# Masks of the second block's attention scores as products on 64-row tiles

## The chip, the cores and the metric

The kernel runs on one core of a Trainium2 chip. The metric is device microseconds of that core, as the median of several executions; the profile is one further execution taken by the hardware profiler. TensorE (PE) multiplies a stationary operand (the weights, up to 128 rows by 128 columns, loaded by its own instruction, PEld in the profile) with a moving operand of up to 512 columns; DVE is VectorE, ACT ScalarE, POOL GpSimd, SP SyncE (which issues the DMAs here).

## The reference

Two transformer blocks on one sequence of 512 tokens with 1024 features, in float32. The first block (grouped-query attention beside a gated delta rule) is not touched here. The second block has two layers, each an attention mixer followed by a SwiGLU network. What matters are the masks of the two mixers:

```python
# layer 0: stick-breaking attention, 16 heads of 64
z = q_blk @ k.T * 64**-0.5
earlier = key_pos < q_pos                      # strictly earlier keys only
log_keep = where(earlier, log_sigmoid(-z), 0)
weight = where(earlier, exp(log_sigmoid(z) + cumsum_from_the_right(log_keep) - log_keep), 0)
out = weight @ v

# layer 1: differential attention, 8 heads, two score maps of 64 features each
visible = key_pos // 64 <= q_pos // 64         # chunks of 64
a = softmax(where(visible, q1 @ k1.T, -1e30)) - lam * softmax(where(visible, q2 @ k2.T, -1e30))
out = a @ v
```

## The kernel before, in words

Everything is one program for all engines: `arrange` writes a list of steps, and each engine's function (`sync`, `tensor`, `vector`, ...) walks the same list and issues its part of each step, with semaphores between the engines. The order comes from a planner: an `Order` object keeps a clock for each engine, `add` moves these clocks by the costs given with a step, and generators ("lanes") put their next step into the list when the clocks say that its inputs are due. So a step's planned cost does not change what the step does, but it can move other steps before or after it.

The bulk of TensorE's work are weight products: every 128x128 block of weights is split into a high and a low part (ACT makes the high part, DVE the low one), and each block costs three products with 512 moving columns (steps `mul`). The attentions' small steps are laid between these products.

First attention of block 2 (`stick_front`, `stick_back`): 8 pairs of heads, m = 0 to 7, and 4 blocks of 128 keys, kb = 0 to 3, that is 32 steps `st_z`. One such step multiplies, for each of the two heads of a pair, a 64-row slice of k with a 64-row slice of q (rows 0 to 63 and rows 64 to 127, so the two products lie on different halves of the array), n = 512, 384, 256 or 128 columns wide by kb, into two PSUM banks. These are float32 products, each issued as two passes. Then the diagonal 128x128 block of each bank gets -1e30 added at and above the diagonal, by a product of a 128x128 identity with a 128x128 mask, both of type float32r: two products of 128 rows and 128 columns per step. ACT then reads both banks (`st_e`), and the later products (`st_w`, `st_t`, `st_o`) follow.

Second attention (`score_lane`): 8 heads, 4 blocks of 128 queries, 32 steps `df_s`. Each has two float32 products of 64 rows (one per score map), 128 to 512 columns wide, then two products of the 128-row identity with one column of a mask, broadcast to 64 columns, which add -1e30 to the last 64 keys of the first 64 queries.

The constants lie in `cst`, loaded by two DMAs at the start (lines 1742 and 1745). DVE makes the float32r copies: `ident_r` at line 2275, first thing in the kernel, `mask_r` at lines 2323 and 2324 inside the step `h_set`. TensorE's lines of the two steps are in `tensor` under `st_z` and `df_s`; in the profile all products carry line 1834, that of the helper `mm`:

```python
for b in range(2):
    i = mm(psum[u.b + b][:, 0:128], ident_r[:, :], mask_r[:, 0:128], False, False)      # st_z
for j in range(2):
    i = mm(psum[u.b + j][:, n - 64:n], ident_r[:, :], mask_r[:, 128:129].to_broadcast([128, 64]), False, True)  # df_s
```

Of the kernel before, what the change touches and what calls it, by code (L numbers as in the profile page):

```python
# [8 lines left out]
F32R = mybir.dt.float32r  # L9
# [18 lines left out]
SET_LN_EXP = 6  # L28

CONST_NAMES = ["ones", "ident", "blk64", "tri_u", "tri_l", "neg_tri_l",  # L30
               "neg_ge", "neg64", "lev01", "lev23", "lev4i"]

VECS = {}
_at = 0
# [200 lines left out]
def arrange(o, n_pairs):  # L235
# [139 lines left out]
    def banked(kind, *key, cost, hold=False, bank=None):  # L375

        u = (bank or ring).take()
        st = o.add(kind, *key, cost=cost, u=u)
        if not hold:
            (bank or ring).give(u)  # L380
        return st
# [855 lines left out]
    def stick_front(m):  # L1237

        while m not in qk_of:
            yield  # L1240
        o.behind(o.at["st_q", m], o.at["st_k", m])
        for kb in range(4):
            f = (4 - kb) / 4
            while not pairs.ready() or not sp.ready():
                yield "DV PE"
            u = pairs.take()
            isp, old = sp.take()
            o.behind(old)
            yield "PE"
            st = o.add("st_z", m, kb, cost=[("PE", 0.3 + 0.86 * f)], u=u)  # L1250
            st.u, st.iqk, st.isp, st.old = u, qk_of[m], isp, old
            yield "AC"
            o.add("st_e", m, kb, cost=[("AC", 0.2 + 0.84 * f)] * 3)
            yield "DV"
            o.add("st_p", m, kb, cost=[("DV", 0.15 + 1.08 * f)])
            yield "AC"
            while not hi.ready():
                yield "AC"
            ih, h_old = hi.take()
            o.behind(h_old)  # L1260
            t = o.now
            st = o.add("st_h", m, kb, cost=[("AC", 0.2 + 0.42 * f)])
            st.ih, st.old = ih, h_old
            t, o.now = o.now, t
            st = o.add("st_g", m, kb, cost=[("PO", 0.1 + 1.0 * f)])
            st.ih, st.old = ih, h_old
            o.now = max(t, o.now)
            yield "DV"
            o.add("st_l", m, kb, cost=[("DV", 0.15 + 1.25 * f)]).ih = ih
            if kb == 3:  # L1270
                qk.give(qk_of[m], o.at["st_z", m, 3])
# [158 lines left out]
    def score_lane(m):  # L1430

        while ("br_out", "q", m) not in o.at or ("br_out", "k", m) not in o.at:
            yield
        iqk = qk_of[m]
        while not at_slots.ready():
            yield
        iat, at_old = at_slots.take()
        for qb in range(4):
            f = (qb + 1) / 4
            while not pp.ready() or not sbp.ready():  # L1440
                yield "PE"
            ip, p_old = pp.take()
            o.now = 0.0
            o.behind(o.at["br_out", "q", m], o.at["br_out", "k", m], p_old)
            yield "PE"
            st = banked("df_s", m, qb, cost=[("PE", 0.25 + 0.86 * f), ("DV", 0.15 + 1.08 * f), ("AC", 0.25 + 0.42 * f),
                                             ("AC", 0.25 + 0.42 * f)], bank=sbp)
            st.iqk, st.ip, st.old = iqk, ip, p_old
            o.spawn(f"dft{m % 2}", mix_lane(m, qb, ip, iat, at_old, iqk))
            yield "DV"  # L1450
# [58 lines left out]
def build(nc, wstream, wba, consts, vecs, cossin, pos, xT, pT, outT):  # L1509
# [6 lines left out]
    with ctx:  # L1516
        def sb(name, shape, dt=F32):
            return ctx.enter_context(nc.sbuf_tensor(name, shape, dt))
# [3 lines left out]
        def sem(name):  # L1522
            if name not in named:
                named[name] = ctx.enter_context(nc.semaphore(name))
            return named[name]
# [27 lines left out]
        st_r = sb("st_r", [128, S], F32R)  # L1553
        kdt = sb("kdt", [128, 2, 128])
        cst = sb("cst", [128, len(CONST_NAMES), 128])
        ident_r = sb("ident_r", [128, 128], F32R)
        mask_r = sb("mask_r", [128, 130], F32R)
        const_r = sb("const_r", [128, 320], F32R)
        CR = {"neg_tri_l": const_r[:, 0:128]}
        side_r = const_r[:, 128:320]  # L1560
# [269 lines left out]
        def tensor(pe):  # L1830
            w = Waits(pe)

            def mm(out, lhsT, rhs, start, stop):
                return pe.matmul(out, lhsT, rhs, start=start, stop=stop, skip_group_check=True)  # L1834
# [5 lines left out]
            for q in steps:  # L1840
# [322 lines left out]
                elif kind == "st_z":  # L2163
# [10 lines left out]
                    for b in range(2):  # L2174
                        r = slice(64 * b, 64 * b + 64)
                        mm(psum[u.b + b][:, 0:n], k_[r, kb * 128:kb * 128 + 128], q_[r, kb * 128:S], True, False)
                    for b in range(2):
                        i = mm(psum[u.b + b][:, 0:128], ident_r[:, :], mask_r[:, 0:128], False, False)
                    i.then_inc(sem("st_z"), 1)
                elif kind == "st_w":  # L2180
                    m, kb = q.key
# [30 lines left out]
                elif kind == "br_ss":  # L2212
                    u = q.u
                    if u.n > 1:
                        w.wait_ge(drained[u.b], u.n - 1)
                    w.wait_ge(sem("br_sq"), at[("br_in",) + q.key].n)
                    mm(psum[u.b][:, :], C["blk64"], br_tmp[q.i][1], True, True).then_inc(filled[u.b], 1)
                elif kind == "df_s":
                    m, qb = q.key
                    u, n = q.u, 128 * qb + 128  # L2220
                    if u.n > 1:
                        w.wait_ge(drained[u.b], u.n - 1)
                    if qb == 0:
                        w.wait_ge(sem("br_out"), max(at["br_out", c, m].n for c in "qk"))
                    q_, k_ = qk2_of[q.iqk]
                    for j in range(2):
                        r = slice(64 * j, 64 * j + 64)
                        mm(psum[u.b + j][:, 0:n], q_[r, qb * 128:n], k_[r, 0:n], True, False)
                    for j in range(2):
                        i = mm(psum[u.b + j][:, n - 64:n], ident_r[:, :], mask_r[:, 128:129].to_broadcast([128, 64]), False, True)  # L2230
                    i.then_inc(filled[u.b], 1)
                elif kind == "df_t":
                    m, qb = q.key
                    u = q.u
                    if u.n > 1:
                        w.wait_ge(drained[u.b], u.n - 1)
                    w.wait_ge(sem("df_p"), at["df_p", m, qb].n)
                    for kb in range(qb + 1):
                        c = slice(kb * 128, kb * 128 + 128)
                        i = tr(psum[u.b][:, c], pp_of[q.ip][:, 0, c])  # L2240
                    i.then_inc(filled[u.b], 1)
                elif kind == "df_o":
                    m, u = q.key[0], q.u
                    if u.n > 1:
                        w.wait_ge(drained[u.b], u.n - 1)
                    for j in range(4):
                        t = at["df_t", m, j].u
                        w.wait_ge(drained[t.b], t.n)
                        if m % 2 == 0:
                            t = at["v_out", 1, j, m // 2].u  # L2250
                            w.wait_ge(drained[t.b], t.n)
                    for kb in range(4):
                        i = mm(psum[u.b][:, kb * 128:S], v8[:, kb, m * 128:m * 128 + 128],
                               at_of[q.iat][:, kb, kb * 128:S], kb == 0, kb == 3)
                    i.then_inc(filled[u.b], 1)
                elif kind == "df_n":
                    u = q.u
                    if u.n > 1:
                        w.wait_ge(drained[u.b], u.n - 1)
                    t = at["df_o", q.key[0]].u  # L2260
                    w.wait_ge(drained[t.b], t.n)
                    mm(psum[u.b][:, :], C["ones"], er_of[1], True, True).then_inc(filled[u.b], 1)

        def vector(dve):
# [7 lines left out]
                w.wait_ge(drained[u.b], u.n)  # L2272

            w.wait_ge(sem("ld_vec"), 32)
            dve.tensor_copy(ident_r[:, :], C["ident"]).then_inc(sem("setup"), 1)
            dve.memset(eps, EPS).then_inc(sem("setup"), 1)
            dve.memset(lam1[:, 0:1], 1.0)
            rcp, trig = Own("df_rcp"), Own("trig_step")
            lam, rope = Own("lam"), Own("br_step")
            for q in steps:  # L2280
# [34 lines left out]
                elif kind == "h_set":  # L2315
# [4 lines left out]
                        dve.tensor_copy(CR[n], C[n])  # L2320
                    for c, v in ((0, 0.0), (64, 1.0), (128, 0.0)):
                        ts(side_r[:, c:c + 64], C["ones"][:, 0:64], v, None, ALU.mult)
                    dve.tensor_copy(mask_r[:, 0:128], C["neg_ge"]).then_inc(sem("setup"), 1)
                    dve.tensor_copy(mask_r[:, 128:130], C["neg64"][:, 0:2]).then_inc(sem("setup"), 1)
                    w.wait_ge(sem("setup"), 4)
                    tt(wb_lo, wb_raw, wb_hi.bitcast(F32), ALU.subtract).then_inc(sem("setup"), 1)
                elif kind == "ar_rot":
# [944 lines left out]
def shape_constants():  # L3272
# [2 lines left out]
    r, c = i[:, None], i[None, :]  # L3275
    m = {"ident": one(r == c), "ones": np.ones((128, 128), np.float32), "blk64": one(r // 64 == c // 64),
         "tri_u": one(r <= c), "tri_l": one(r >= c), "neg_tri_l": -one(r >= c),
         "neg_ones": -np.ones((128, 128), np.float32), "strict_u": one(r < c), "neg_ge": -1e30 * one(r >= c),
         "neg64": -1e30 * one((r < 64) & (c < 64))}
    lev = []  # L3280
    for s in range(5):
        w = 1 << s
# [141 lines left out]
```

## Time and profile before

| | before |
|---|---|
| median of 3 runs | 2189.46 us (2187.49 to 2189.53) |
| profiled execution | 2186.7 us from its first to its last instruction; the page gives no other time for it |
| TensorE products (PE) | 2133.8 us busy, 98% |
| weight loads (PEld) | 1685.9 us, 77% |
| DVE / ACT / POOL | 1247.0 / 1038.3 / 224.2 us |

The profiled execution's span is 2.8 us under the median and 0.8 us under the fastest run. [...]

### The profile page before, as it was taken

How to read it: one execution, taken by the hardware profiler on the slowest of the kernel's cores; microseconds unless marked ns; L12 is line 12 of the kernel's file. 1: busy time of each engine (PE TensorE's matmuls, PEld its weight loads, DVE VectorE, ACT ScalarE, POOL GpSimd, SP SyncE). 2: the span in 40 equal slices, each digit the busy share in tenths (PEclk: the TensorE clock that was granted, in tenths of full speed). 3: DMA queues.
4: the chain of work that ended last, by engine and by line, in shares of the span. 5: the costliest groups of instructions: out<-in, count | busy, mean ns of one | idle time of the engine just before them, and what ended most of it. 6: DMA issues, size and time to landing. Idle time of an engine off the chain costs nothing.

```text
span 2186.7 us, 35850 instructions
## 1 busy us (share of the span) xinstructions
PE 2133.8 (98%) x14982; PEld 1685.9 (77%) x14982; DVE 1247.0 (57%) x2247; ACT 1038.3 (47%) x2012; POOL 224.2 (10%) x240
## 2 busy tenths in 40 slices
PE   8999999999999999999999999999999999999999
PEld 6777676777777887877777888888777777888887
DVE  6667677666654456655557542445577676443442
ACT  6656565566555235656655332233455544332331
POOL 0112221221220010100001000000101001000000
PEclk9999999999999999999999999999999999999999
DMA  4221211221214432211112222222211112222222
GB/s 177 99 79 63 78 65 50 89 68 50 97 50 153 142 135 78 70 67 59 58 39 82 97 97 97 97 97 97 82 62 63 63 59 97 97 97 96 97 97 77
DMA packets 36226, 186.68 MB, mean 85 GB/s; under 512 B 4560, under 2 KB 4944, under 8 KB 16992
## 3 DMA queue, kind: packets, MB, share of 16 engines
q1 hardware_dynamic: 36064, 184.38, 24.7%
q8 instruction: 118, 1.93, 0.4%
q14 instruction: 44, 0.36, 0.1%
HBM read 172.80 MB, written 7.90 MB: 83 GB/s over the span
## 4 chain that ended last, share of the span: by engine, by line
PE 89%; DVE 6%; ACT 3%; issue 2%; DMA 0%; SPq 0%; POOL 0%; DVEq 0%; ACTq 0%
PE ps L1834 88%; PE ps L1837 1%; ACT arena L2779 1%; DVE spl L2286 1%; ACT spl L2782 0%; ACT hh L2779 0%; DVE x L2644 0%; DMA raw<-wstream 0%; DVE x L2402 0%; DVE arena L2587 0%; DVE x L2573 0%; DVE arena L2485 0%; DVE arena L2569 0%; DVE hl L2595 0%; ACT on_t L2779 0%
## 5 line engine op out<-in xcount | busy, mean ns | idle before, releaser
L1834 PE MATMUL ps<-hh,spl 128*128 128x512 f32 (+1 forms) x3152 | 1024.1, 399 | 6.4 <-DVE hl L2577 2.1
L1834 PEld LDWEIGHTS ps<-hh,spl 128*128 128x128 f32 x3152 | 584.6, 189 | 139.5 <-issue 19.6
L1834 PE MATMUL ps<-hl,spl 128*128 128x512 f32 (+1 forms) x1568 | 620.8, 396 | 0.0
L2286 DVE TENSOR_TENSOR spl<-raw,spl 128x512 fp32r<-128x512 f32 x596 | 421.2, 731 | 153.6 <-ACT spl L2782 152.4
L1834 PE MATMUL ps<-arena_r,spl 128*128 128x512 f32 x1968 | 467.2, 392 | 10.3 <-DVE arena_r L2298 8.4
L1834 PEld LDWEIGHTS ps<-arena_r,spl 128*128 128x128 f32 x1968 | 371.1, 189 | 89.6 <-issue 10.5
L2782 ACT ACTIVATE spl<-raw 128x512 fp32r<-128x512 f32 x596 | 345.3, 619 | 143.9 <-PE ps L1834 138.8
L1834 PEld LDWEIGHTS ps<-hl,spl 128*128 128x128 f32 x1568 | 295.9, 189 | 63.0 <-issue 9.1
L1834 PE MATMUL ps<-arena 32*32 32x32 f32 (+6 forms) x5664 | 218.2, 224 | 16.8 <-issue 10.5
L2779 ACT ACTIVATE arena<-arena 128x512 f32<-128x512 f32 (+3 forms) x220 | 142.3, 648 | 189.7 <-DVE arena L2649 140.8
L1834 PEld LDWEIGHTS ps<-arena 32*32 32x32 f32 (+4 forms) x5664 | 126.2, 116 | 98.2 <-issue 79.4
L2782 ACT ACTIVATE arena_r<-arena 128x512 fp32r<-128x512 f32 x64 | 40.3, 631 | 197.0 <-DVE arena L2656 191.7
L2644 DVE TENSOR_TENSOR x<-x,ps 128x512 f32<-128x512 f32 x64 | 43.8, 684 | 133.6 <-PE ps L1834 133.6
L2779 ACT ACTIVATE arena<-ps 128x256 f32<-128x256 f32 (+5 forms) x116 | 69.0, 599 | 99.8 <-PE ps L1834 98.2
L2779 ACT ACTIVATE arena<-ps,small 128x512 f32<-128x512 f32 (+3 forms) x126 | 70.9, 566 | 90.0 <-DVE small L2745 53.9
L3248 POOL TENSOR_TENSOR arena<-arena 128x512 f32<-128x512 f32 x29 | 38.6, 1332 | 616.0 <-ACT arena L2779 616.0
L1834 PE MATMUL ps<-spl,hh 128*128 128x256 f32 x512 | 98.0, 291 | 2.7 <-DVE pad L2720 1.5
L2653 DVE TENSOR_TENSOR arena<-ps,arena 128x512 f32<-128x512 f32 x44 | 30.4, 691 | 104.4 <-PE ps L1834 104.4
L1834 PEld LDWEIGHTS ps<-spl,hh 128*128 128x128 f32 x512 | 80.8, 192 | 9.9 <-issue 6.2
L2649 DVE TENSOR_TENSOR arena<-ps,arena 128x512 f32<-128x512 f32 x44 | 30.4, 691 | 77.2 <-PE ps L1834 74.8
L1834 PE MATMUL ps<-spl,hl 128*128 128x256 f32 x256 | 72.6, 284 | 0.0
L2782 ACT ACTIVATE arena<-ps 128x256 f32<-128x256 f32 (+2 forms) x88 | 39.5, 449 | 65.0 <-PE ps L1834 51.2
(258 smaller groups left out, 2117.0 us busy)
## 6 DMA issues: line engine op xcount, KB each, us to landing
raw<-wstream SPq DMA_DIRECT2D x148, 1024.0 KB, 4.9
arena<-spill SPq DMA_DIRECT2D x17, 256.0 KB, 5.3
GS<-g_rows SPq DMA_DIRECT2D x16, 256.0 KB, 3.4
spill<-x SPq DMA_DIRECT2D x14, 256.0 KB, 2.0
arena<-arena SPq DMA_DIRECT2D x18, 128.0 KB, 2.2
x<-xT SPq DMA_DIRECT2D x4, 512.0 KB, 6.4
spill<-arena SPq DMA_DIRECT2D x8, 256.0 KB, 2.0
x<-xT SPq DMA_DIRECT2D x1, 2048.0 KB, 7.8
```

The source lines that it names most:

```text
L1834: return pe.matmul(out, lhsT, rhs, start=start, stop=stop, skip_group_check=True)
L1837: return pe.transpose(out, in_, C["ident"])
L2286: tt(spl[:, p % 2, 1, c], raw[:, p % 2, c], spl[:, p % 2, 0, c].bitcast(F32), ALU.subtract) \
L2644: tt(X[q.m], X[q.m], psum[q.u.b][:, :], ALU.add).then_inc(drained[q.u.b], 1)
L2649: tt(f_sl[q.i], psum[q.u.b][:, :], SQ[q.name][2], ALU.mult).then_inc(drained[q.u.b], 1)
L2653: tt(p, psum[q.u.b][:, :], SQ[q.g.name][2], ALU.mult).then_inc(drained[q.u.b], 1)
L2779: return act.activation(out, in_, func, **kw)
L2782: return act.activation(out, in_, ACT.Copy)
L3248: tt(acc, acc, tmp[q.i], ALU.add).then_inc(sem("sq_pool"), 1)
```

## The change

The masks of both attentions are made by products whose stationary and moving operand have 64 rows. `ident_r` goes; `mask_r` becomes three 128x128 float32r arrays, each of them the same 64 rows twice (once for rows 0 to 63, once for rows 64 to 127): `neg_lo` and `neg_hi` (-1e30 where column c >= r % 64, and where c >= 64 + r % 64) and `rep64` (1 where c == r % 64). A `st_z` step now issues four products, two of 64 columns for each head; a `df_s` step issues two, as before, on 64 rows. The planned TensorE cost of both steps falls by 0.1. `cst` gets one array more (12 in place of 11), the first DVE instruction becomes a memset that was issued two instructions later before, the mask copies in `h_set` are wider, and the DMA scratch size of the program is set to 8192.

```diff
-CONST_NAMES = [..., "neg_ge", "neg64", ...]
+CONST_NAMES = [..., "neg_lo", "neg_hi", "rep64", ...]
...
-            st = o.add("st_z", m, kb, cost=[("PE", 0.3 + 0.86 * f)], u=u)
+            st = o.add("st_z", m, kb, cost=[("PE", 0.2 + 0.86 * f)], u=u)
...
-            st = banked("df_s", m, qb, cost=[("PE", 0.25 + 0.86 * f), ("DV", 0.15 + 1.08 * f), ("AC", 0.25 + 0.42 * f),
+            st = banked("df_s", m, qb, cost=[("PE", 0.15 + 0.86 * f), ("DV", 0.15 + 1.08 * f), ("AC", 0.25 + 0.42 * f),
...
-        ident_r = sb("ident_r", [128, 128], F32R)
-        mask_r = sb("mask_r", [128, 130], F32R)
+        mask_r = sb("mask_r", [128, 3, 128], F32R)
...
-                    for b in range(2):
-                        i = mm(psum[u.b + b][:, 0:128], ident_r[:, :], mask_r[:, 0:128], False, False)
+                    for half in range(2):
+                        for b in range(2):
+                            r, c = slice(64 * b, 64 * b + 64), slice(64 * half, 64 * half + 64)
+                            i = mm(psum[u.b + b][:, c], mask_r[r, half, :], mask_r[r, 2, 0:64], False, False)
...
                     for j in range(2):
-                        i = mm(psum[u.b + j][:, n - 64:n], ident_r[:, :], mask_r[:, 128:129].to_broadcast([128, 64]), False, True)
+                        r = slice(64 * j, 64 * j + 64)
+                        i = mm(psum[u.b + j][:, n - 64:n], mask_r[r, 2, :], mask_r[r, 0, 127:128].to_broadcast([64, 64]), False, True)
...
-            dve.tensor_copy(ident_r[:, :], C["ident"]).then_inc(sem("setup"), 1)
+            dve.memset(lam1[:, 0:1], 1.0).then_inc(sem("setup"), 1)
             dve.memset(eps, EPS).then_inc(sem("setup"), 1)
-            dve.memset(lam1[:, 0:1], 1.0)
...
-                    dve.tensor_copy(mask_r[:, 0:128], C["neg_ge"]).then_inc(sem("setup"), 1)
-                    dve.tensor_copy(mask_r[:, 128:130], C["neg64"][:, 0:2]).then_inc(sem("setup"), 1)
+                    masks = CONST_NAMES.index("neg_lo")
+                    dve.tensor_copy(mask_r[:, 0:2, :], cst[:, masks:masks + 2, :]).then_inc(sem("setup"), 1)
+                    dve.tensor_copy(mask_r[:, 2, :], C["rep64"]).then_inc(sem("setup"), 1)
...
-    nc = _bacc.Bacc("TRN2", target_bir_lowering=False, num_devices=1)
+    nc = _bacc.Bacc("TRN2", target_bir_lowering=False, num_devices=1, dynamic_dma_scratch_size=8192)
```

## Rows read from the trace of the kernel before

**Rows 1.** The page: head, and the chain of waits by engine.
```profile
span 2186.7 us, 35850 instructions
...
PE 89%; DVE 6%; ACT 3%; issue 2%; DMA 0%; SPq 0%; POOL 0%; DVEq 0%; ACTq 0%
```

**Rows 2.** Windows: length, busy PE, PEld, DVE, ACT, POOL (instructions), clock, DMA, GB per second.
```profile
916.00:1165.00 249.00, 246.94 (x1382) 184.41 (x1383) 134.05 (x245) 146.32 (x254) 17.18 (x32) 1.00 0.16 56
1556.00:1800.00 244.00, 238.17 (x1222) 175.46 (x1223) 167.64 (x326) 128.93 (x294) 22.50 (x16) 0.99 0.19 61
```

**Rows 3.** The chain that ended last: start, length, what, how many.
```profile
916.10 245.36 PE ps L1834 x1373
```

**Rows 4.** What PE waited for, first attention (916 to 1165): total us, times, longest.
```profile
PE ps L1834 <- DVE arena_r L2523: 1.8, 1, 1.8
```

**Rows 5.** The same, second attention (1555 to 1800).
```profile
PE ps L1834 <- ACT arena L2779: 3.9, 3, 1.8
PE ps L1834 <- DVE pad L2720: 1.5, 1, 1.5
```

**Rows 6.** Groups by form: the mask products, their count, busy us and mean ns.
```profile
L1834 PE MATMUL ps<-mask_r,ident_r 128*128 128x128 f32 x64 | 14.0, 301 | 0.0
L1834 PE MATMUL ps<-mask_r,ident_r 128*128 128x64 f32 x64 | 13.1, 286 | 0.0
```

**Rows 7.** Timeline of PE, one step of the first attention: start, length, engine, what.
```profile
930.84 0.59 PE L1834 MATMUL ps<-arena 64*128 64x384 f32 x1
931.26 0.49 PE L1834 MATMUL ps<-arena 64*128 64x384 f32 x2
931.68 0.33 PE L1834 MATMUL ps<-mask_r,ident_r 128*128 128x128 f32 x1
931.85 0.27 PE L1834 MATMUL ps<-mask_r,ident_r 128*128 128x128 f32 x1
931.96 0.45 PE L1834 MATMUL ps<-GS_r,const_r 128*128 128x512 f32 x1
932.24 0.40 PE L1834 MATMUL ps<-arena_r,const_r 128*128 128x512 f32 x1
932.48 0.40 PE L1834 MATMUL ps<-GS_r,const_r 128*128 128x512 f32 x1
```

**Rows 8.** Timeline of PEld (weight loads) inside the same step.
```profile
930.94 0.19 PEld L1834 LDWEIGHTS ps<-arena 64*128 64x128 f32 x2
931.79 0.19 PEld L1834 LDWEIGHTS ps<-mask_r,ident_r 128*128 128x128 f32 x1
```

**Rows 9.** Timeline of PE, a step on two column halves: 64-column weights, 384 columns.
```profile
945.19 0.54 PE L1834 MATMUL ps<-arena 128*64 128x384 f32 x2
945.57 0.49 PE L1834 MATMUL ps<-arena 128*64 128x384 f32 x2
945.99 0.50 PE L1834 MATMUL ps<-hl,spl 128*128 128x512 f32 x1
```

**Rows 10.** Timeline of PE, one step of the second attention, also 384 columns.
```profile
1585.46 0.49 PE L1834 MATMUL ps<-arena 64*128 64x384 f32 x2
1585.88 0.30 PE L1834 MATMUL ps<-mask_r,ident_r 128*128 128x64 f32 x1
1586.13 0.36 PE L1834 MATMUL ps<-spl,hh 128*128 128x256 f32 x1
```

**Rows 11.** Timeline of DVE at the start of the kernel.
```profile
6.76 0.23 DVE L2275 CAST ident_r<-cst 128x128 fp32r<-128x128 f32 x1 [6.76 <-DMA cst<-consts]
32.57 0.22 DVE L2323 CAST mask_r<-cst 128x128 fp32r<-128x128 f32 x1
37.53 0.90 DVE L2286 TENSOR_TENSOR spl<-raw,spl 128x512 fp32r<-128x512 f32 x1 [0.97 <-ACT spl L2782]
```

**Rows 12.** DMA issues: the second load of constants.
```profile
cst<-consts SPq DMA_DIRECT2D x1, 576.0 KB, 10.6
```

**Rows 13.** A window after PE's longest wait of the second attention.
```profile
1580.95:1584.33 3.38, 3.38 (x11) 2.35 (x12) 0.14 (x1) 1.07 (x3) 0.00 (x0) 0.58 0.10 18
```

More of the change, by code:

```diff
@@ L30 @@
 CONST_NAMES = ["ones", "ident", "blk64", "tri_u", "tri_l", "neg_tri_l",
-               "neg_ge", "neg64", "lev01", "lev23", "lev4i"]
+               "neg_lo", "neg_hi", "rep64", "lev01", "lev23", "lev4i"]
 VECS = {}
@@ L3277, in shape_constants @@
          "tri_u": one(r <= c), "tri_l": one(r >= c), "neg_tri_l": -one(r >= c),
-         "neg_ones": -np.ones((128, 128), np.float32), "strict_u": one(r < c), "neg_ge": -1e30 * one(r >= c),
-         "neg64": -1e30 * one((r < 64) & (c < 64))}
+         "neg_ones": -np.ones((128, 128), np.float32), "strict_u": one(r < c), "neg_lo": -1e30 * one(c >= r % 64),
+         "neg_hi": -1e30 * one(c >= 64 + r % 64), "rep64": one(c == r % 64)}
     lev = []
```

## The prediction

> **What bounds the kernel now.** Three views in this order. First the page's head and the chain of waits by engine: 89% of the span of 2186.7 us is TensorE [rows 1], so the question is only what the change does to TensorE's own stream. The change touches two stages; the windows of these come second. In the first attention TensorE is busy 246.94 of 249 us, in the second 238.17 of 244, while DVE and ACT are at 54 to 69% and 53 to 59% [rows 2]: TensorE bounds both, with 2.1 and 5.8 us in which it has nothing to do. Third, which waits these are: the chain runs through the first attention as one piece of 245.36 us of products [rows 3], and the one larger wait of TensorE there (1.8 us) is on DVE, at the stage's end [rows 4]; in the second attention it waits 3.9 us in three times for ACT and 1.5 us once for DVE [rows 5]. So a nanosecond taken from a product is a nanosecond of the end in the first attention, and nearly one in the second.
>
> A busy share of 98% would say the same of an array that is half idle between products, so what a mask costs is read from starts of rows in the timeline. The mask products come in 64 of 128 columns (first attention) and 64 of 64 columns (second), 14.0 and 13.1 us busy together, 27.1 us [rows 6]. That the form with half the columns is hardly shorter says already that columns aren't what they pay for.
>
> **The change part by part.**
>
> *What a mask costs before.* One step with 384 columns [rows 7]: the first pass of the two 64-row products starts at 930.84, the second at 931.26, the first mask at 931.68, the second at 931.85, the next ordinary product at 931.96, the one after it at 932.24, and from there an ordinary product takes 0.24 us (932.24 to 932.48). So there are two intervals of 0.42 us in the passes, and they aren't the same thing. The step on column halves has the same 384 columns but weights half as wide: its first interval is 0.38 us, its last again 0.42 [rows 9]. So the first one contains a weight load in front of an empty array, which halves with the weights' width: twice the difference of 0.04 to 0.05 is about 0.1 us, and the mask's load does take 0.11 us from start to start (931.68 to 931.79) [rows 7, 8]. That leaves 0.42 - 0.11 = 0.31 to 0.32 us for the columns of a pass, and 0.42 - 0.32 = 0.10 us behind the last pass in which nothing new enters the array. I call that 0.10 us the cost of going from 64-row to 128-row products: it is there after the column halves too, with weights of another width, so it's no load.
>
> From the end of the last pass's columns (931.26 + 0.32 = 931.58) to the start of the next ordinary product's own columns (932.24 - 0.24 = 932.00) go 0.42 us. Sum of its parts: change 0.10, load of mask 1 0.11, load of mask 2 0.11 (mask 1's columns hide in it), load of the next product's weights 0.11 (mask 2's columns hide in it): 0.43. The second attention's step has the same intervals up to the mask (1585.46 to 1585.88), and the mask takes 0.25 in place of 0.28 us to the next product's row [rows 10], whose load still ends 0.11 behind that of mask 2: also 0.42 us.
>
> *First attention after.* The four products are on 64 rows as the scores before them, so the change of 0.10 us comes behind them and not ahead. The load for the first pair can run under the last pass of the scores: the passes' own second load starts at 930.94, 0.32 us ahead of its pass, under the running first pass [rows 8]. The two halves of the array run side by side (a single timeline row holds the pair that starts at 931.26 [rows 7]), so the four products are two pairs in time. The second pair's load can start only as the first pair's begins to be used: 0.11. Then its 64 columns: a 128-column mask takes 0.17 from its own load on (931.68 to 931.85), less 0.11 is 0.05 to 0.06, so 64 columns are 0.03. Then the change 0.10 and the next load 0.11. Together 0.35 us against 0.42: 0.07 us a step, times 32 steps (half of the 64 mask products) 2.2 us.
>
> *Second attention after.* One pair: columns 0.03, change 0.10, next load 0.11, together 0.24 against 0.42: 0.18 us a step, times 32, 5.8 us. Of this I let a tenth go (0.6 us), because the stage has some waits on other engines which a faster TensorE only lengthens [rows 5].
>
> *Bounds of the new product*, a 64-row float32r product of 64 columns, which the trace before does not hold. Best: the second pair's load is hidden too, the first attention's step then costs 0.03 + 0.03 + 0.10 + 0.11 = 0.27, a gain of 0.15 x 32 = 4.8, with the 5.8 together 10.6 us. Worst with pairs side by side: no load hidden, each pair pays 0.11 + 0.03: first attention 0.28 + 0.21 = 0.49, a loss of 0.07 x 32 = 2.2; second 0.14 + 0.21 = 0.35, a gain of 0.07 x 32 = 2.2; together 0. Worst of all, the halves one after another: first 4 x 0.14 + 0.21 = 0.77, a loss of 11.2; second 0.28 + 0.21 = 0.49, a loss of 2.2; 13.4 us slower. I take the value worked out above, since it rests on the rows of the very products that stand in front of the mask (same halves, same width of weights).
>
> [...]
>
> *The order.* Both planned costs fall by 0.1, so the planner's TensorE clock runs ahead less and steps behind the 64 places can come one or two weight products later in the list than before. In stages with 2 and 6 us of waits in 249 and 244 us [rows 2] this has little to win and more to lose; bounds -2 to +8 us, I take 0.
>
> *Beside TensorE, all at zero.* DVE loses a copy of 0.23 us at 6.76, where it had waited for a DMA, and gains at 32.57 some 0.2 to 0.4 us (two 128x128 arrays more to copy, at 0.22 each); 4 us later it waits 0.97 us for ACT, ahead of 37.53 [rows 11], which takes this up. If that cover is gone, 0.4 us. The second load of constants grows from 576 to 640 KB; it lands 10.6 us after its issue, which is among the first of the program, and the masks in it are read at 32.57 [rows 11, 12]. The page's list of DMA issues has SP's queue alone; I know of no DMA here that the smaller scratch could slow.
>
> *Sum.* 2.2 + 5.8 - 0.6 = 7.4 us off the profiled 2186.7, that is 2179.3; the median lies 2.8 us over the span, so 2182.1 us. No wait is added to any queue. What is late next: the same TensorE stream.
>
> **The rivals.**
>
> *The second attention gives its part back.* Where TensorE waits for DVE's or ACT's steps between the scores, a shorter mask only lengthens the wait. For it: the waits of rows 5. Against: TensorE is busy 98% of the stage and DVE 69% [rows 2]. Half of the 5.8 lost gives 2184.5, all of it 2187.3.
>
> *The loads stay exposed* (the worst case with pairs side by side): 2189.5, no change. Against it the load rows named above.
>
> [...]
>
> *The two halves run one after another*: 2202.9. Against it the pair in one row.
>
> **How the numbers follow.** Forecast as worked out (2179 to 2185): 0.62. The order wins a few us on top (2178): 0.05. Second attention gives back: 0.11, half of it still faster by 0.2%. Loads exposed: 0.07. Hold from the order: 0.12, half of it over the bound. Halves in sequence: 0.03. A measurement of this kernel can tell about 0.2%, 4.4 us, from no change, so faster means under 2185.1 and slower over 2193.8: faster 0.62 + 0.05 + 0.05 = 0.72, same 0.06 + 0.07 + 0.06 = 0.19, slower 0.06 + 0.03 = 0.09. The range 2178 to 2189 takes in the best bound (2178.9) and all that the second attention can give back, and leaves out the exposed loads' upper half, the holds and the sequence, under 2 in 10.
>
> **What would show it.** In the profile after: mask products as 64*128 forms with 64 columns, 128 records in the first attention and 64 in the second; the pair's two rows starting within 0.01 us; from a last pass with 384 columns to the first mask 0.32 in place of 0.42 us; then 0.13 to 0.14 to the second pair (first attention), and from there to the next ordinary product's row 0.13. The window of the first attention is 2 us shorter, that of the second 5 to 6 us. Wrong would be: 0.42 us still ahead of the first mask (loads exposed or another cost in the change of type), pair rows 0.1 us apart (sequence), or waits of TensorE for DVE and ACT that grew by more than 2 us in either attention [rows 4, 5] (order).

## The result, and the profile after

The changed kernel takes 2173.4 us (median of 4 runs, 2171.6 to 2174.62) against 2188.72 for the kernel before (4 runs, 2187.49 to 2189.53). The ratio is 0.9935 with a 95% interval of 0.9922 to 0.9947, so 14.2 us less, between 11.6 and 17.1 (the two medians lie 15.3 us apart). I had forecast 2182.1 in a range from 2178 to 2189: the direction was right, the gain is about twice as large and outside the range.

The page's head and the group of the new products in the changed kernel (line, engine, operation, form, count | busy us, mean ns | idle before):

```profile
span 2171.8 us, 35977 instructions
...
PE 89%; DVE 6%; ACT 3%; issue 2%; DMA 0%; SPq 0%; POOL 0%; DVEq 0%; ACTq 0%
```

```profile
L1833 PE MATMUL ps<-mask_r 64*128 64x64 f32 x192 | 31.6, 378 | 0.0
```

The busy time of the masks has even grown, from 27.1 us [rows 6] to 31.6. It is the time in which at least one mask row stands open, rows that overlap counted once. But a row can stand open under other rows: in the step below, the last score pass (930.85, 0.49 us long) is open until 931.34, past the starts of both mask pairs. So it says nothing about the gain. The chain of waits does, where a stage is one piece of products. First attention, changed kernel (start, length, what, count):

```profile
915.79 241.92 PE ps L1833 x1437
```

That is 3.4 us less than before [rows 3]. The second attention isn't one piece; there TensorE's waits changed (changed kernel, 1551 to 1785; total us, times, longest):

```profile
PE ps L1833 <- ACT arena L2781: 3.4, 3, 1.8
PE ps L1836 <- DVE arena L2762: 0.5, 1, 0.5
```

The wait of 1.5 us on DVE [rows 5] is gone. To place the rest I used the fact that the 7680 products with split weights stand in one and the same sequence in every kernel of this study: the difference of the start times of the nth of them in two traces says how far one kernel is ahead there. From the 2688th (924 us in the trace before) to the 3584th (1194 us) these products span the first attention but its first step, from the 5184th (1562 us) to the 6144th (1835 us) the second. The changed kernel gained 3.4 us in the first and 11.2 in the second; it was 0.4 ahead of both, and gained nothing in the feed-forward stages. Together that is 15.0.

One step of the first attention in the changed kernel, timelines of PE and of PEld (each row from a narrow window), to be read beside rows 7 and 8. A step's two float32 products leave four rows, two for each product; over the first attention (916 to 1165) these are 128 rows for 64 products in both kernels, while the 64 float32r masks of before leave 64:

```profile
930.43 0.59 PE L1833 MATMUL ps<-arena 64*128 64x384 f32 x2
930.85 0.49 PE L1833 MATMUL ps<-arena 64*128 64x384 f32 x2
930.88 0.49 PE L1833 MATMUL ps<-mask_r 64*128 64x64 f32 x2
931.21 0.28 PE L1833 MATMUL ps<-mask_r 64*128 64x64 f32 x2
931.41 0.50 PE L1833 MATMUL ps<-GS_r,const_r 128*128 128x512 f32 x1
931.75 0.39 PE L1833 MATMUL ps<-arena_r,const_r 128*128 128x512 f32 x1
```

```profile
930.86 0.19 PEld L1833 LDWEIGHTS ps<-mask_r 64*128 64x128 f32 x2
931.18 0.19 PEld L1833 LDWEIGHTS ps<-mask_r 64*128 64x128 f32 x2
```

From the scores' first row to the start of the second ordinary product it is 931.75 - 930.43 = 1.32 us; before, it was 932.24 - 930.84 = 1.40. The first pair's load starts at 930.86, under the last pass of the scores. The second pair's starts only at 931.18, when by my estimate of 0.32 us the columns of that pass are through (930.85 + 0.32 = 931.17). In four steps the distance from the first pair's load to the second's follows the width of the pass: 0.43 us with 512 columns (918.81 to 919.24), 0.32 with 384, 0.22 with 256 (938.16 to 938.38) and 0.12 with 128 (947.83 to 947.95).

### The profile page after: what moved, and what is told of

Read it like the earlier page. It is cut to its first block, busy times and chain, and to the rows that moved or that the text cites. A ratio compares the mean times of both kernels' runs of the same rounds, so it can differ in the third digit from the quotient of the medians.

```text
span 2171.8 us, 35977 instructions
## 1 busy us (share of the span) xinstructions
PE 2123.1 (98%) x15046; PEld 1687.2 (78%) x15046; DVE 1251.4 (58%) x2246; ACT 1038.6 (48%) x2012; POOL 225.2 (10%) x240
## 4 chain that ended last, share of the span: by engine, by line
PE 89%; DVE 6%; ACT 3%; issue 2%; DMA 0%; SPq 0%; POOL 0%; DVEq 0%; ACTq 0%
PE ps L1833 87%; PE ps L1836 1%; ACT arena L2781 1%; DVE spl L2287 1%; ACT spl L2784 1%; ACT hh L2781 0%; DVE x L2646 0%; DMA raw<-wstream 0%; DVE x L2404 0%; DVE arena L2589 0%; DVE x L2575 0%; DVE arena L2487 0%; DVE arena L2571 0%; DVE arena L2306 0%; DVE hl L2597 0%
```

## The experiments

Twelve kernels, each timed beside the kernel before. "First" and "second" are the gains over the kernel before inside the two attentions, read from one profile as above; the median is from the timed runs (4 to 11 of each kernel), and the gains named below with an interval come from the ratio.

| kernel | median us | ratio (95%) | first us | second us |
|---|---|---|---|---|
| changed | 2173.4 | 0.9935 (0.9922 to 0.9947) | 3.4 | 11.2 |
| e1 costs only | 2182.1 | 0.9972 (0.9962 to 0.9982) | 0.0 | 5.4 |
| e2 masks only | 2178.2 | 0.9957 (0.9944 to 0.9969) | 3.4 | 6.9 |
| e3 first only | 2184.0 | 0.9984 (0.9975 to 0.9993) | 3.4 | 0.1 |
| e4 second only | 2175.5 | 0.9947 (0.9935 to 0.9960) | -0.2 | 11.2 |
| e5 one move | 2184.7 | 0.9991 (0.9982 to 1.0000) | 0.0 | 2.7 |
| e6 head by head | 2173.6 | 0.9936 (0.9923 to 0.9948) | 3.4 | 11.3 |
| e7 cost 0.05 | 2181.6 | 0.9970 (0.9961 to 0.9980) | 3.4 | 0.9 |
| e8 cost 0.10 | 2183.1 | 0.9986 (0.9977 to 0.9995) | 3.4 | 0.9 |
| e9 cost 0.20 | 2172.9 | 0.9936 (0.9924 to 0.9948) | 2.1 | 10.3 |
| e10 cost 0.10 late | 2176.5 | 0.9952 (0.9938 to 0.9966) | 3.4 | 7.6 |
| e11 no masks | 2166.9 | 0.9906 (0.9893 to 0.9920) | 9.1 | 10.7 |
| e12 truer costs | 2173.5 | 0.9938 (0.9925 to 0.9950) | 3.5 | 9.7 |

**e1, the planned costs alone.**

```diff
-... cost=[("PE", 0.3 + 0.86 * f)], u=u)            # st_z
+... cost=[("PE", 0.2 + 0.86 * f)], u=u)
...
-... cost=[("PE", 0.25 + 0.86 * f), ...             # df_s
+... cost=[("PE", 0.15 + 0.86 * f), ...
```

> The kernel before, with the planned TensorE costs of the changed one (0.2 and 0.15) and the old 128-row mask products. My theory, from the lag of the weight products behind those of before (3.3 us over the first attention, 11.2 us over the second): the products themselves give 0.08 x 32 = 2.6 and 0.19 x 32 = 6.1 us, 8.7 together, and the order that the planner makes of the new costs gives the other 6; so this one is 4 to 7 us faster than before, most of it in the second attention, where the hold of 1.5 us and the half clock behind it are gone. Rival A, the products did it all (an earlier end of the masks lets ACT and DVE start earlier, and so the holds go): within 1.5 us of before. Rival B, the changed start (constants, DMA scratch) did part of it: no change here, and the same lag in every kernel that has the new start.

Measured 6.1 us faster (3.9 to 8.3), nothing in the first attention, 5.4 in the second. This is as expected. No product is different here, only the written order. TensorE's waits in the second attention (1545 to 1800) have a third line before that rows 5 leave out:

```profile
PE ps L1837 <- DVE arena L2760: 1.6, 2, 0.8
```

With it they were 7.0 us in all; in e1 they are 3.6:

```profile
PE ps L1834 <- ACT arena L2779: 3.2, 3, 1.8
PE ps L1837 <- DVE arena L2760: 0.2, 1, 0.2
PE ps L1834 <- DVE pad L2720: 0.2, 1, 0.2
```

**e2, the masks alone**: the changed kernel with 0.3 and 0.25 in place of 0.2 and 0.15. Its list of steps is that of the kernel before, step for step.

> The changed kernel with the old planned costs (0.3 and 0.25), so the old order with the new 64-row masks. My theory: 8 to 9 us faster than before (2.6 in the first attention, 6 in the second), and the wait of 1.5 us with the half clock behind it is still there. Rival A: 15 us faster, as the changed kernel. My prediction's own sum for the products was 7.4.

Measured 9.4 us faster (6.8 to 12.3), a little more than expected. The wait of DVE's `pad` is still there, 1.3 us, and behind it the fallen clock (window of e2: length, PE, PEld, DVE, ACT, POOL busy, clock, DMA, GB/s):

```profile
1577.30:1580.70 3.40, 3.40 (x12) 2.37 (x13) 0.10 (x1) 1.21 (x3) 0.00 (x0) 0.59 0.13 24
```

So products and order are two gains that add but for about a us: 9.4 + 6.1 against 14.2. In the second attention 6.9 + 5.4 is 1.1 us more than the 11.2 of both together. Most of that lies in shared waits: against the kernel before, TensorE's waits there fell by 3.4 us in e1 and by 0.4 in e2, but by 3.1 in the changed kernel. With the list the same, each of the 64 steps can be compared with its own twin. From the start of the last score pass to the second product behind the mask, 26 steps of the first attention gain 0.07 to 0.09 us and six gain 0.22; all 32 together gain 3.4. The six are those with another product on column halves right behind the mask. First the kernel before, then e2 (timeline of PE, the same step):

```profile
979.94 0.70 PE L1834 MATMUL ps<-arena 64*128 64x256 f32 x4
980.57 0.44 PE L1834 MATMUL ps<-mask_r,ident_r 128*128 128x128 f32 x2
980.94 0.87 PE L1834 MATMUL ps<-arena 128*64 128x384 f32 x4
```

```profile
979.49 0.70 PE L1833 MATMUL ps<-arena 64*128 64x256 f32 x4
979.83 0.50 PE L1833 MATMUL ps<-mask_r 64*128 64x64 f32 x4
980.26 0.87 PE L1833 MATMUL ps<-arena 128*64 128x384 f32 x4
```

From the scores to the column halves it was 1.00 us and is 0.77. Before, the array went from row halves to whole rows for the mask and from these to column halves, two changes of form; now it goes once. By the prediction's terms the way from the mask's row to that of the column halves was two loads of 0.11, the second mask's columns 0.05 and a change 0.10, together 0.37 us, and the rows before have 980.94 - 980.57 = 0.37. So a change costs about 0.10 us here, with the load behind it not hidden; this is my estimate, worked out from rows, and no run changes the form alone. In the second attention 30 of the 32 steps gain 0.16 to 0.21 us; all 32 together gain 6.0. The other 0.9 us lies between the steps: one wait of 0.7 us is gone, the one of 1.5 shrank to 1.3, and one of 0.3 is new.

**e3 and e4, one attention each.** e3 has the second attention's mask on 128 rows again, e4 the first one's (as two products of 128 columns, with the constants for them copied at the start), each with the old planned cost of that step.

```diff
 # e3
...
-i = mm(psum[u.b + j][:, n - 64:n], mask_r[r, 2, :], mask_r[r, 0, 127:128].to_broadcast([64, 64]), False, True)
+i = mm(psum[u.b + j][:, n - 64:n], mask_r[:, 2, :], mask_r[:, 0, 127:128].to_broadcast([128, 64]), False, True)
...
 # e4
...
-i = mm(psum[u.b + b][:, c], mask_r[r, half, :], mask_r[r, 2, 0:64], False, False)
+i = mm(psum[u.b + b][:, 0:128], ident_r[:, :], full_r[:, :], False, False)
...
```

> The changed kernel, with the second attention's mask as a product of 128 rows again (stationary and moving operand 128 rows, 64 columns, as before; it adds -2e30 in place of -1e30) and its old planned cost. First attention as in the changed kernel. My theory: the first attention gives 3.3 us as in the changed kernel (2.6 of it by the products) and nothing in the second beyond what the order does: 2 to 5 us faster than before. If the excess of the second attention were due to the first attention's order, 8 us.

> The changed kernel, with the first attention's mask as two products of 128 rows and 128 columns again (identity and mask, as before) and its old planned cost. My theory: nothing in the first attention, 6 us from the second's products and up to 5 from its order: 8 to 12 us faster than before. Rival A gives 11.

Both came as expected: 3.5 us (1.5 to 5.5) and 11.6 (8.8 to 14.2). The second attention's 11 us need nothing from the first.

**e5, one moved step.** In the kernel before, one step is taken out of the planner's list and put in again further back:

```diff
     arrange(order, n_pairs)
+    moved = order.at["br_out", "q", 1]
+    order.steps.remove(moved)
+    order.steps.insert(order.steps.index(order.at["br_ss", "k", 1]), moved)
```

> The kernel before, with one single step moved in the written order: br_out of q of head 1 (two DVE products of 0.69 us) goes behind the br_in of k of the same head, where the changed order has it; masks and planned costs as before. My theory: TensorE's wait of 1.5 us in front of the first v product, and the half clock behind it, were due to these two DVE instructions standing ahead of the one that frees the bank; so this move alone gives 2.6 to 3 us, all of it between the scores (0,1) and (0,2), half of what the whole order gave (5.4). Rival: the wait has another cause (the mask's length, DVE's load as a whole): within 1 us of before, and the wait is there.

Measured 2.0 us (0 to 3.9) in the timed runs, which alone would leave room for nothing at all; the profile places it: 2.6 us between the 5184th and the 5248th weight product, 0.1 behind them. DVE before, then the product that waits for it:

```profile
1578.28 0.69 DVE L2745 TENSOR_REDUCE small<-ps 128x2 f32<-128x512 f32 x1 [0.30 <-PE ps L1834]
1578.89 0.68 DVE L2736 TENSOR_TENSOR arena<-arena 128x512 f32<-128x512 f32 x1
1579.60 0.69 DVE L2741 TENSOR_TENSOR arena<-arena 128x512 f32<-128x512 f32 x1
1580.21 0.68 DVE L2720 TENSOR_TENSOR pad<-ps,arena 128x512 f32<-128x512 f32 x1
```

```profile
1580.95 0.39 PE L1834 MATMUL ps<-spl,hh 128*128 128x256 f32 x1 [1.50 <-DVE pad L2720]
```

and in e5, DVE and PE (lines 2723, 2739 and 2744 are 2720, 2736 and 2741 of before):

```profile
1577.60 0.69 DVE L2748 TENSOR_REDUCE small<-ps 128x2 f32<-128x512 f32 x1 [0.30 <-PE ps L1837]
1578.20 0.68 DVE L2723 TENSOR_TENSOR pad<-ps,arena 128x512 f32<-128x512 f32 x1
...
1579.00 0.68 DVE L2739 TENSOR_TENSOR arena<-arena 128x512 f32<-128x512 f32 x1
1579.71 0.69 DVE L2744 TENSOR_TENSOR arena<-arena 128x512 f32<-128x512 f32 x1
```

```profile
1578.94 0.50 PE L1837 MATMUL ps<-spl,hh 128*128 128x256 f32 x2 [0.17 <-DVE pad L2723]
```

Line 2720 frees the bank that the next products want. The two DVE instructions of `br_out` (lines 2736 and 2741) stood ahead of it. Behind the wait they caused, the granted clock averaged 0.58 over 3.38 us [rows 13]. With the two behind line 2720, the wait is 0.17 us, and the clock of e5 right behind stays full (window of e5, columns as above):

```profile
1578.40:1583.00 4.60, 4.34 (x25) 2.92 (x25) 1.97 (x4) 2.85 (x8) 0.05 (x1) 1.00 0.08 14
```

So this one place holds half of the order's 5.4 us. Of the other 2.8 us, 2.1 are waits of e1 that shrank elsewhere (for ACT from 3.9 to 3.2 us, for DVE's line 2760 from 1.6 to 0.2). Which moves did that I did not take apart, and 0.7 us has no place.

**e6, another order of the four products.**

```diff
-for half in range(2):
-    for b in range(2):
+for b in range(2):
+    for half in range(2):
```

> The changed kernel, with the four mask products of the first attention issued head by head (both halves of head 0, then both of head 1) in place of half by half. Same products, same order elsewhere. My theory: a load for the same half of the array can't start before the product in front of it there has begun, and products start in order; so two loads of 0.11 us stand exposed in place of one: 0.11 us a step, 32 steps, 3.4 us slower than the changed kernel (about 2177), all in the first attention. Rival, the loads are pulled ahead freely or the pairs did not run side by side in the first place: the same time as the changed kernel, within 1 us.

A miss: the same time as the changed kernel. The rows are the same as well (PE, one step of e6):

```profile
927.83 0.92 PE L1833 MATMUL ps<-arena 64*128 64x384 f32 x4
928.29 0.49 PE L1833 MATMUL ps<-mask_r 64*128 64x64 f32 x2
928.61 0.28 PE L1833 MATMUL ps<-mask_r 64*128 64x64 f32 x2
928.82 0.50 PE L1833 MATMUL ps<-GS_r,const_r 128*128 128x512 f32 x1
```

The program that the build makes of e6 holds the four products head by head, as written (twice row half 0, then twice row half 1), and still the pairs start at 928.29 and 928.61, 0.32 us apart, as in the changed kernel (930.88 and 931.21, 0.33). As I read it, the products for the two halves of the array did not wait here for each other in the order in which they were issued.

**e7, e8, e9, e10, e12, the planner's cost of `df_s`** (in the changed kernel; 0.05, 0.10, 0.20, 0.10 for the heads 4 to 7 only, and 0.24 with 0.36 for `st_z`).

> The changed kernel, with the planned TensorE cost of df_s at 0.05 + 0.86 f in place of 0.15. Only the order of the second attention changes. If the order's gain came from a plan nearer to the truth (rival), this one is worse than the changed kernel by 2 us or more, since the true cost of the step (0.24 + 0.86 f with both changes of mode beside those the plan adds) is above 0.15. If it was luck of single moves (my theory), it lands anywhere between 6 us slower and 3 us faster, with the sign not to be told from the cost. It is also a candidate for a faster version.

> As e7_df_cost_005, with 0.10. The rival has it between the changed kernel and that one; my theory has no order between the three.

> The changed kernel with the planned TensorE cost of df_s at 0.20 + 0.86 f. 0.05 and 0.10 were 8 to 10 us slower than 0.15, because the last head's scores were placed some 35 weight blocks later and TensorE then waited 5 to 6 us at the stage's end; with 0.20 they stand 4 blocks earlier than with 0.15. My theory (single moves, no trend): no wait at the end, between 2172 and 2178. A trend with the cost would put it between 0.15 (2173.4) and the old 0.25 (2178.2), near 2176.

> The changed kernel with 0.10 for the heads 4 to 7 only, 0.15 for 0 to 3. The last head's scores are placed 15 weight blocks earlier than in the changed kernel. My theory: the start as in the changed kernel, no wait at the end: 2171 to 2176. A candidate for a faster version. If the loss of the kernel with 0.10 came from the late heads' cost as such, 2180 or more.

> The changed kernel with planned costs nearer to what its steps take in the trace: 0.36 + 0.86 f for st_z and 0.24 + 0.86 f for df_s, in place of 0.2 and 0.15. If the order gained because the plan came nearer to the truth (rival), this is as fast as the changed kernel or faster. My theory, luck of single moves: its order is almost that of the kernel before, so it has the wait of 1.5 us and the half clock again and takes what the new products with the old order took, 2178.

With the planned cost at 0.05, 0.10, 0.15, 0.20 and 0.24 the second attention gained 0.9, 0.9, 11.2, 10.3 and 9.7 us, and 6.9 with 0.25. e7 and e8 lose at the stage's end, where the last head's scores come late in the list and TensorE waits for the chain behind them (e8, waits of TensorE):

```profile
PE ps L1833 <- DVE arena_r L2525: 5.9, 3, 3.6
```

e8 is no better than e7, so there is no trend there. e9, at 2172.9 us, came as I expected from single moves. Its 2.1 us in the first attention say nothing against the masks: its 32 steps take what those of the changed kernel take. The missing 1.2 us lies behind them, between the 3456th and the 3488th product, where TensorE is as busy but at a lower clock (windows of e9 and of the changed kernel, columns as above):

```profile
1155.00:1168.00 13.00, 11.04 (x44) 8.57 (x41) 6.76 (x13) 5.31 (x11) 0.10 (x1) 0.74 0.01 2
```

```profile
1156.00:1169.00 13.00, 11.04 (x48) 8.74 (x47) 7.72 (x13) 5.54 (x11) 1.33 (x1) 0.87 0.01 2
```

e10 was a small miss: 2176.5 us where I expected 2171 to 2176 and no wait at the stage's end, and TensorE waits 1.0 us there for the same DVE line.

e12 was a miss for me: I expected the old wait. Its list has in the second attention exactly one step elsewhere than the kernel before, the one of e5, and between the 5184th and 5248th product it gains 3.2 us where e2 gains 0.7. A planned cost of 0.24 moves that step, 0.25 doesn't. That single move is worth 2.8 us with the new masks (9.7 in e12 against 6.9 in e2), as it was worth 2.7 with the old ones (e5). So the rival, that a truer plan gives the better order, isn't excluded by e12; but 0.15, 0.20 and 0.24 end within 1.6 us of each other in the second attention, and with 0.10 the gain is lost, so single moves count, and a hundredth in a cost can decide on one. None of these kernels is faster than the changed one beyond the intervals.

**e11, no masks at all.** Both attentions' mask products are left out.

> The changed kernel in its order, without the mask products of both attentions (their masks are left out of the computation): what the new masks still cost. By my sum of a step: first attention 0.03 for the first pair's columns, 0.11 for the second pair's load, together 0.14 less what a load hides, so 0.13 x 32 = 4.3 us; second 0.03 x 32 = 0.9 us; together 5 us faster than the changed kernel, about 2168. If the second pair's load were hidden, since the order of the four products made no difference: 0.05 x 32 and 0.9, 2.5 us, about 2171. The waits on DVE can move this by a us or two; the lag within the first attention tells.

Against the changed kernel, the steps of the first attention take 0.14 to 0.15 us less and those of the second mostly 0.03; the sums over 32 are 4.6 and 0.8. This is the price that I had worked out for an exposed load of the second pair (0.11) and 0.03 us of columns. The first attention as a whole is 5.7 us ahead of the changed kernel. What goes beyond the steps' 4.6 lies behind its last mask, where the clock stayed full in e11 (1.00 from 1150 to 1163 us, against the 0.87 of the changed kernel above). The timed median is 2166.9, 6.5 us under the changed kernel, where I expected about 5. The second attention as a whole didn't gain, as TensorE's waits for DVE grew from 0.5 to 2.7 us (e11, 1535 to 1800):

```profile
PE ps L1836 <- DVE arena L2755: 1.9, 2, 1.3
PE ps L1833 <- DVE x L2639: 0.8, 1, 0.8
```

## Why the prediction was wrong

*The order* is the step that failed. I took it at 0, with bounds from 2 us faster to 8 slower; it made the kernel 5.4 us faster in the profile and 6.1 in the timed runs (e1), outside these bounds. With the products alone the median is 2178.2 (e2), just inside the range; the order took it out. I had the place and its price in hand: the wait of 1.5 us and the 3.38 us at a mean clock of 0.58 behind it, which I put at 3.38 x 0.42 = 1.4 us, together 2.9 [rows 5, 13]. e5 measured 2.6: a wait shorter by 1.3 us, and the stretch of 13 rows behind it, from the first product after the wait to the last `spl,hl` product, 3.81 us before (1580.95 to 1584.76), took 2.59 (1578.94 to 1581.53). I used them only as something that the new order might add. That the same event stood in the kernel before and could go was not weighed, and which instructions stood ahead of the late one was in the DVE timeline of before, in the two rows above it. I also read the waits for DVE in the second attention as 1.5 us once; the view has 1.6 us more, of which e1 took 1.4. The hold from the order, to which I gave 0.12, was the mechanism with the wrong sign: in the changed kernel the order added no such wait, and TensorE's waits in the second attention fell from 7.0 to 3.9 us. The line "the order wins a few us on top" stood there with a chance of 0.05 and 2178 us.

*First attention*, 2.2 forecast, 3.4 measured (e2, e3). The step of 0.35 against 0.42 us was right: a gain of 0.08 was measured in 26 of 32. The mis-sized term is the number of such steps: I took an ordinary product behind every mask, but six have a product on column halves there, and gain 0.22.

*Second attention*, 5.2 forecast after a tenth taken off, 6.9 measured (e2). The step was 0.18 by my sum and about 0.19 in the rows, 6.0 for all 32. The tenth that was to be lost to other waits had the wrong sign: what lies between the steps shrank by 0.9 us.

*The load under the running pass* held: the first pair's load starts at 930.86, 0.3 us ahead of where I put the end of the scores' last pass (931.17). My reading that the second pair's load is exposed held as well (0.14 us a step in e11), and its reason agrees with the rows: that load starts at 931.18, where I put the end of the last pass's columns (931.17) and so the first use of the first pair. What fell is a reason that I added for e6 alone, that products of both halves start in the order of issue.

*What I said the rows would show* was wrong in its parts and nearly right in the sum. From the last pass to the first mask's row I had 0.32 us, to the second pair's 0.13 to 0.14 more, to the next ordinary product 0.13 more, together 0.58 to 0.59; the rows have 0.03, 0.33 and 0.20, together 0.56. I had taken a row to begin when the product before it has passed its columns. That was my reading of rows 7, and no run shows it; here the first mask's row begins 0.03 us behind the start of a pass whose columns I put at 0.32 us. So I place the columns by the load at 931.18 and the next ordinary product at 931.41.

*Held*: the second attention did not give its part back, and the halves run side by side (the four mask rows of the step above are two pairs in time, at 930.88 and 931.21). Nothing speaks against the start of the kernel, constants and scratch at 0, but it was not run alone: at the 2688th product the kernels with the new start are 0.1 us behind to 3.0 ahead of the kernel before, and those with the old one 0.4 ahead (e1) and 0.8 behind (e5), in one profile each.

## What to carry to other kernels

In this kernel a small product between big ones cost, as I work it out from the starts of rows, by its changes of array form (about 0.10 us each) and by the loads that stand exposed there (0.11 us each), hardly by its columns (0.03 us for 64). So try to give such a product the form of its neighbour, and count what stands behind it as well as ahead. Where a program plans its own order, a changed cost estimate is a second change: run it alone, and first look in the trace of before at which waits a small shift could remove. A stage whose waits come from the written order can spread by several us between orders that look alike: here the second attention gained from 0.9 to 11.2 us with the same products.

## What the runs showed of the hardware

Behind the wait of 1.3 to 1.5 us for DVE's `pad` the granted clock fell in all three kernels that have it (means of 0.58, 0.59 and 0.51 over 3.4 us before, in e2 and in e3; 0.50 in each half us from 1581.5 to 1584 before). In the other eleven traces, where this wait is 0.2 us or absent, its mean over the 3.4 us behind `pad` is 1.00.

But after one and the same wait (1.8 us for ACT) the granted clock also fell in one trace and not in another. Ahead of the second attention TensorE works 3.3 of 5 us in two kernels with the same order there; in the one the mean clock is 0.76, in the other 1.00 (windows of the kernel before and of e12):

```profile
1555.00:1560.00 5.00, 3.33 (x8) 2.34 (x9) 3.03 (x6) 2.47 (x4) 0.00 (x0) 0.76 0.10 16
```

```profile
1549.00:1554.00 5.00, 3.37 (x13) 2.46 (x14) 2.99 (x6) 2.47 (x4) 0.00 (x0) 1.00 0.17 26
```

It is worth 1.6 us between the 5120th and the 5184th product: e5, e7, e11 and e12 gain that much there, the others nothing. What decides it is open. One profile can differ by that much from another though the products and their order are the same there, so a gain of 2 us needs the timed runs or the step by step comparison.
